# Expert gathers of a two-layer diffusion backbone: rolled rounds with staged indices, or written out with constant waits

## The chip, the cores and the metric

The kernel runs on one core of a Trainium2 chip. The metric is the device time of one execution in microseconds (us). The engines are named as in the profile: PE (matrix products), PEld (its weight loads), DVE (vector work), ACT (activations), POOL (general purpose; here it issues the gathers) and SP (it issues the plain transfers). A name with q behind it (POOLq) is the engine's sequencer.

## The reference

Two layers are applied to 128 context tokens (the prompt) and to 512 latent tokens (the sample), with the same weights. A layer is a mixer (state-space scan and differential attention in layer 0, windowed attention and pooling in layer 1) and then an expert stage. The part that the change touches is the expert stage: for each token, 8 heads pick 16 of 16384 experts each, which gives 128 rows of 1024 f32 numbers in a table u and 128 rows in a table v.

```python
def peer(h, w_q, sub_keys, u_tab, v_tab):
    ...
    s1, i1 = lax.top_k(s[:, :, 0], PEER_TOPK)
    s2, i2 = lax.top_k(s[:, :, 1], PEER_TOPK)
    cand = (s1[..., :, None] + s2[..., None, :]).reshape(t, PEER_HEADS, PEER_TOPK * PEER_TOPK)
    cidx = (i1[..., :, None] * PEER_NKEYS + i2[..., None, :]).reshape(t, PEER_HEADS, PEER_TOPK * PEER_TOPK)
    best, pos = lax.top_k(cand, PEER_TOPK)
    idx = jnp.take_along_axis(cidx, pos, axis=-1)
    gate = jax.nn.softmax(best, axis=-1)
    ...
        a = jax.nn.gelu(jnp.einsum('td,thkd->thk', xc, jnp.take(u_tab, ic, axis=0), preferred_element_type=F32))
        return jnp.einsum('thk,thkd->td', (gc * a).astype(v_tab.dtype), jnp.take(v_tab, ic, axis=0))
```

## The kernel before

Tokens lie on the 128 partitions, so there is one prompt tile and there are four sample tiles. The expert stage runs for ten pairs of layer and tile, in this order: (0, prompt), (0, sample 1 to 4), (1, prompt), (1, sample 1 to 4). They are called tiles 0 to 9 here. Each has a **u stage** and then a **v stage** of 128 rows each. A row is one indirect DMA of 512 KB: every partition receives the table row that its index names (line 1764). The rows land in a ring of eight slots in SBUF.

In the u stage DVE takes the dot product of each landed row with the tokens (line 1806, both operands in SBUF) and so frees the slot. Then ACT applies gelu (line 1842) and DVE multiplies by the gates (line 1852) into `w_all`. In the v stage the slots 0, 2, 4 and 6 go to PE, which multiplies each row with a diagonal matrix of weights that ACT has made (line 1876) and adds it up in two PSUM banks (lines 1883 and 1884). The slots 1, 3, 5 and 7 go to DVE, which multiplies and adds into `acc` (line 1895). Last, DVE adds the two sums, scales, and adds the result to `x` (lines 1964 to 1967).

POOL's program is rolled. A stage is 16 rounds of eight gathers; the first two rounds are written out and the other fourteen are a loop of seven passes. Each round first copies its eight index columns from `expert` to `islot` (line 1757) and waits for that copy; before each gather it waits until the slot's last row is used, with a wait value held in a register and an increment of `granted` (line 1763). In the v stage ACT copies eight weights per round from `w_all` to `wslot` (line 1864), and DVE's first row of a round waits for that. PE opens the two sums of a tile with a product of zeros (line 1907) and closes them with another (line 1954), and DVE clears `acc` (line 1857). On ACT, PE and DVE the rows of the v stage are written out as long as other work stands between them, and looped after that.

The other work is a chain of Python generators, `beside`: the sample's mixer of layer 0 and its routing (top-16 searches), the prompt's layer 1, then the sample's mixer and routing of layer 1. Each `piece()` emits the next step of that chain between rows, so its order against the rows is fixed when the program is written. `u_every` and `v_every` say how many rows stand between two pieces. For tiles 6 to 9 `u_every` is 128: one piece in the whole u stage, behind its rows; and `v_every` is 8. When tile 6 starts, only sample tile 1 is routed in layer 1. The other three take 15 pieces each (eight searches over 128 keys, two lists each, four over 256 candidates, three of index arithmetic), 45 in all: tile 6 takes 18 of them, tile 7 takes 18 and tile 8 takes the last 9. Gathers are issued in order, and a v row may be requested as soon as its slot is free, so POOL runs ahead across the ends of the stages by up to eight rows.

Of the kernel before, what the change touches and what calls it, by code (L numbers as in the profile page):

```python
# [53 lines left out]
ROUNDS = HK // RING  # L54
PE_ROWS = (0, 2, 4, 6)
DVE_ROWS = (1, 3, 5, 7)
DIAGS = len(PE_ROWS)
# [57 lines left out]
def build(nc, I, O):  # L115
    with ExitStack() as ctx:
# [1419 lines left out]
        u_used, v_used, diag_ready = sem("u_rows_used"), sem("v_rows_used"), sem("diagonals_ready")  # L1536
        staged, w_staged, granted = sem("indices_staged"), sem("weights_staged"), sem("slots_granted")
        acc_used, w_granted = sem("v_rows_added"), sem("weights_space_granted")
        dots_kept, sum_done, sum_read = count("dots_kept"), count("expert_sum_done"), count("expert_sum_read")
# [6 lines left out]
        aslot = view("PEER", 2176, 2 * RING)  # L1546
        islot = view("PEER", 2208, 2 * RING).bitcast(U32).rearrange("p (s n) -> p s n", s=2)
        wslot = view("PEER", 2240, 2 * RING).rearrange("p (s n) -> p s n", s=2)
        peer_rounds, peer_tiles, tiles_summed = [0], [0], [0]

        @block.tensor
        def _(pe):

            pe.sem_inc(v_used, DIAGS)

# [97 lines left out]
        def route(l, t, n, n_t):  # L1653
# [52 lines left out]
            @block.vector  # L1706
            def _(dve):
                v = nc.vector

                if l:  # L1710
                    dve.wait_ge(staged, (t + 1) * 2 * ROUNDS)
# [27 lines left out]
        def u_free(pool, j, r):  # L1739

            pool.wait_ge(u_used, r * RING + (j + 1))

        def v_free(pool, j, r):

            if j in PE_ROWS:
                pool.wait_ge(v_used, r * len(PE_ROWS) + (DIAGS + PE_ROWS.index(j) + 1))
            else:
                pool.wait_ge(acc_used, r * len(DVE_ROWS) + (DVE_ROWS.index(j) + 1))

        def gather_rounds(table, t, first, first_round, later, later_round, ready):  # L1750


            s0 = peer_rounds[0]
            peer_rounds[0] += ROUNDS
# [12 lines left out]

            @block.gpsimd
            def _(pool):
                pool.wait_ge(*ready)  # L1770

                def first_wait(j):
                    if first is not None:
                        first(pool, j, first_round)
                one_round(pool, 0, 0, first_wait)
                one_round(pool, 1, 1, lambda j: later(pool, j, later_round))
                with pool.Fori(1, ROUNDS // 2) as i:
                    for parity in range(2):
                        one_round(pool, i * 2 + parity, parity,
                                  lambda j, parity=parity: later(pool, j, i * 2 + (parity - 1 + later_round)))  # L1780
            return s0

        tables = [I["peer_u"].rearrange("l e d -> (l e) d"), I["peer_v"].rearrange("l e d -> (l e) d")]
        PAIR = 2 * RING
        NP, ND = len(PE_ROWS), len(DVE_ROWS)

        def experts(l, t, beside, u_every, v_every):
# [4 lines left out]
            k = peer_tiles[0]  # L1792
            peer_tiles[0] += 1
            s_u = gather_rounds(tables[0], t, v_free if k else None, ROUNDS * k - 1, u_free, ROUNDS * k, routed[l, t])
            s_v = gather_rounds(tables[1], t, u_free, ROUNDS * (k + 1) - 1, v_free, ROUNDS * k, routed[l, t])
# [8 lines left out]
            def dot(dve, j, arrival, kept):  # L1804
                dve.wait_ge(slot_in[j], arrival)
                nc.vector.tensor_tensor_reduce(ring[:, j, :], ring[:, j, :], h[:, t, :], 1.0, 0.0, ALU.mult, ALU.add,  # L1806
                                               kept).then_inc(u_used, 1)
            n = 0
            while n < HK and not done:
                if n % RING == 0:  # L1810
                    u_step = u_every()

                @block.vector
                def _(dve):
                    for m in range(n, n + u_step):
                        dot(dve, m % RING, 16 * (s_u + m // RING + 1), dots[:, m:m + 1])
                n += u_step
                piece()
            if n < HK:

                full_pair = -(-n // PAIR)

                @block.vector
                def _(dve):
                    for m in range(n, full_pair * PAIR):
                        dot(dve, m % RING, 16 * (s_u + m // RING + 1), dots[:, m:m + 1])
                    if full_pair * PAIR < HK:
                        with dve.Fori(full_pair, HK // PAIR) as i:
                            for m in range(PAIR):
                                dot(dve, m % RING, i * 32 + 16 * (s_u + m // RING + 1), aslot[:, m:m + 1])  # L1830
                            dve.wait_ge(u_used, i * PAIR + (HK * k + PAIR))
                            dve.wait_ge(dots_kept.sem, (i - full_pair) + dots_kept.n) if dots_kept.n else None
                            nc.vector.tensor_copy(dots[:, bass.ds(i * PAIR, PAIR)], aslot).then_inc(dots_kept.sem, 1)
                            dve.wait_ge(dots_kept.sem, (i - full_pair) + (dots_kept.n + 1))
                        dots_kept.n += HK // PAIR - full_pair

            @block.scalar
            def _(act):
                act.wait_ge(u_used, HK * (k + 1))
                if dots_kept.n:  # L1840
                    act.wait_ge(*dots_kept.now())
# [3 lines left out]
            acc = h[:, t]  # L1845

            @block.vector
            def _(dve):
                dve.wait_ge(*gelued)
                if k:  # L1850
                    dve.wait_ge(w_staged, ROUNDS * k)
# [3 lines left out]
            @block.vector  # L1855
            def _(dve):
# [213 lines left out]
```

## Time and profile before

| | |
|---|---|
| time, median of 3 runs | 5962.31 us (5957.02 to 5976.11) |
| profiled execution, span from the first to the last instruction | 5960.5 us |
| PE, DVE, ACT, POOL busy | 2762.7, 3514.5, 655.5, 3165.8 us |
| gathers | 2560, which is 1342.34 MB of the 1543.67 MB moved |
| TensorE clock granted, mean | 0.748 |

The profile gives no other time of the profiled execution than its span, which lies 1.8 us below the median of the runs. Busy counts only the instructions themselves: time between two gathers, in which POOL does nothing that the profile shows, is not in its 3165.8 us. The DMA share is the mean busy share of the core's 16 DMA engines.

### The profile page before, as it was taken

The page shows a single profiled execution, that of the slowest core. Times are in us where ns is not written, and L with a number is a line of the kernel's source. Part 1 is how long each engine was busy: PE and PEld are TensorE (multiplying, and loading weights), DVE is VectorE, ACT ScalarE, POOL GpSimd, SP SyncE. Part 2 cuts the span into 40 slices and gives each one's busy share as a digit, 9 for nine tenths or more (in the row PEclk, how much of TensorE's full clock was granted, in tenths as well). Part 3 has the DMA queues.
Part 4 walks back from the last instruction along what each step waited for, and adds up shares of the span by engine and source line. Part 5 has one row for each costly group of instructions (what it writes and reads, how often), then busy time and mean ns, then how long its engine had stood idle before and what let it go on. Part 6 is the DMA issues. An engine that isn't in the chain of part 4 may idle for free.

```text
span 5960.5 us, 37467 instructions
## 1 busy us (share of the span) xinstructions
PE 2762.7 (46%) x7984; PEld 1261.7 (21%) x7999; DVE 3514.5 (59%) x6779; ACT 655.5 (11%) x1644; POOL 3165.8 (53%) x2884
## 2 busy tenths in 40 slices
PE   7755545578503572470264164588305306216126
PEld 1343223233201111140022022343102102002002
DVE  6023565762499744558645746833677777775664
ACT  1111111230001000110010011211001001001001
POOL 0000315550177654556775776742277777777776
PEclk9767668798757886795696597698658759659569
DMA  5243546782188896898897898865389899999899
GB/s 207 81 122 111 206 96 250 249 271 76 61 300 289 281 338 231 301 333 272 315 340 287 301 341 302 311 232 210 129 307 330 302 322 327 312 324 329 305 324 333
DMA packets 462311, 1543.67 MB, mean 259 GB/s; under 512 B 48604, under 2 KB 62044, under 8 KB 457772
## 3 DMA queue, kind: packets, MB, share of 16 engines
q0 software_dynamic: 368640, 1342.34, 64.1%
q1 hardware_dynamic: 93512, 199.50, 9.9%
q8 instruction: 64, 1.05, 0.1%
q14 instruction: 95, 0.78, 0.0%
HBM read 1529.38 MB, written 12.29 MB: 259 GB/s over the span
## 4 chain that ended last, share of the span: by engine, by line
PE 25%; DMA 23%; DVE 20%; issue 15%; POOL 14%; ACT 1%; POOLq 1%; SPq 1%; DVEq 1%; ACTq 0%
POOL arena L1764 13%; DMA arena<-in_peer_v_dram,arena 9%; DVE arena L1806 6%; DMA arena<-in_peer_u_dram,arena 6%; PE ps L1610 4%; PE ps L1883 3%; PE ps L1884 3%; DMA arena<-in_ada_w_dram 3%; PE ps L661 3%; PE ps L771 2%; DVE arena L1895 2%; PE ps L313 2%; DMA arena<-in_odd_w_in_dram 2%; PE ps L810 2%; DMA arena<-in_peer_w_q_dram 1%
## 5 line engine op out<-in xcount | busy, mean ns | idle before, releaser
L1764 POOL DMA_INDIRECT arena<-in_peer_u_dram,arena x1280 | 1590.6, 1243 | 929.7 <-DVE arena L1806 438.6
L1764 POOL DMA_INDIRECT arena<-in_peer_v_dram,arena x1280 | 1401.9, 1095 | 849.4 <-PE ps L1884 301.6
L1806 DVE CUSTOM_DVE_ANT_0 arena<-arena 128x1024 f32<-128x1024 f32 x1280 | 1546.8, 1225 | 471.5 <-DMA arena<-in_peer_u_dram,arena 429.6
L1883 PE MATMUL ps<-arena 128*128 128x512 f32 x1280 | 750.4, 670 | 2076.8 <-ACT arena L1876 1591.1
L1895 DVE SCALAR_TENSOR_TENSOR arena<-arena 128x1024 f32<-128x1024 f32 x640 | 822.7, 1285 | 801.4 <-DMA arena<-in_peer_v_dram,arena 612.6
L1883 PEld LDWEIGHTS ps<-arena 128*128 128x128 f32 x1280 | 210.4, 200 | 2517.9 <-issue 1275.3
L1757 POOL COPY arena<-arena 128x8 uint32 (+1 forms) x320 | 173.3, 541 | 998.6 <-DVE arena L1730 997.3
L1884 PE MATMUL ps<-arena 128*128 128x512 f32 x1280 | 692.9, 624 | 0.0
L1876 ACT ACTIVATE arena<-arena 128x128 f32<-128x128 f32 x640 | 249.4, 401 | 1147.8 <-PE ps L1884 1145.8
L1884 PEld LDWEIGHTS ps<-arena 128*128 128x128 f32 x1280 | 257.4, 201 | 333.9 <-issue 333.9
L1610 PE MATMUL ps<-arena 128*128 128x128 f32 (+1 forms) x1024 | 291.6, 444 | 55.8 <-DMA arena<-in_peer_w_q_dram 55.8
L661 PE MATMUL ps<-arena 128*128 128x512 f32 (+1 forms) x480 | 211.8, 605 | 147.7 <-DMA arena<-in_odd_w_in_dram 108.6
L313 PE MATMUL ps<-arena 128*2 128x512 f32 x384 | 186.7, 643 | 94.3 <-DMA arena<-in_ada_w_dram 94.0
L1610 PEld LDWEIGHTS ps<-arena 128*128 128x128 f32 x1024 | 162.9, 199 | 185.9 <-issue 185.8
L685 PE MATMUL ps<-arena 128*128 128x128 f32 (+2 forms) x390 | 67.5, 321 | 261.5 <-DVE arena L1857 73.9
L1560 DVE MAX8 arena<-arena 128x8 f32<-128x128 f32 (+1 forms) x240 | 68.7, 328 | 178.0 <-ACT arena L1640 173.6
L771 PE MATMUL ps<-arena 128*128 128x512 f32 x320 | 149.6, 626 | 44.3 <-DMA arena<-in_odd_w_out_dram 29.5
L661 PEld LDWEIGHTS ps<-arena 128*128 128x128 f32 x480 | 98.8, 208 | 257.4 <-issue 255.0
L633 PE MATMUL ps<-arena 128*128 128x128 f32 x160 | 35.5, 395 | 234.3 <-DVE arena L623 234.3
L1842 ACT ACTIVATE arena<-arena 128x128 f32<-128x128 f32 x10 | 3.1, 309 | 1208.7 <-DVE arena L1806 1208.7
L685 PEld LDWEIGHTS ps<-arena 128*128 128x128 f32 (+2 forms) x390 | 53.8, 178 | 297.1 <-DVE arena L1857 74.4
L810 PE MATMUL ps<-arena 128*16 128x512 f32 (+1 forms) x256 | 114.2, 609 | 2.0 <-ACT arena L640 2.0
(230 smaller groups left out, 2610.5 us busy)
## 6 DMA issues: line engine op xcount, KB each, us to landing
arena<-in_ada_w_dram SPq DMA_DIRECT2D x24, 2048.0 KB, 11.1
arena<-in_peer_w_q_dram SPq DMA_DIRECT2D x16, 2048.0 KB, 13.6
arena<-in_peer_u_dram,arena POOLq DMA_INDIRECT x1280, 6.0
arena<-in_peer_v_dram,arena POOLq DMA_INDIRECT x1280, 6.0
arena<-in_even_w_in_dram SPq DMA_DIRECT2D x8, 2048.0 KB, 13.7
arena<-mod_rows SPq DMA_DIRECT2D x8, 1536.0 KB, 6.6
arena<-in_odd_w_in_dram SPq DMA_DIRECT2D x6, 2048.0 KB, 19.3
arena<-s_in SPq DMA_DIRECT2D x4, 2048.0 KB, 10.3
```

The costliest lines, as they stand in the source:

```text
L313: nc.tensor.matmul(bank(i)[0:2, :], cond[:, j, :], w[:, j, :], start=(j == 0), stop=False)
L661: ins = nc.tensor.matmul(bank(i)[:, 0:ncols], hT[:, k, n * P:(n + 1) * P], w[:, k, :], start=(k == 0), stop=(k == KD - 1))
L771: ins = nc.tensor.matmul(bank(i), cat(k)[:, n * P:(n + 1) * P], w[:, k, :], start=(k == 0), stop=(k == KD - 1))
L810: ins = nc.tensor.matmul(bank(i)[0:n_ch, :], hT[:, k, s:T:S], w[:, k, :], start=(k == 0), stop=(k == KD - 1))
L1610: ins = nc.tensor.matmul(bank(i)[:, 0:T], w[:, k, c * P:(c + 1) * P], hT[:, k, 0:T], start=(k == 0), stop=(k == KD - 1))
L1757: nc.gpsimd.tensor_copy(islot[:, parity], expert[:, t, bass.ds(r * RING, RING)]).then_inc(staged, 1)
L1764: nc.gpsimd.indirect_dma_start(out=ring[:, j, :], out_offset=None, in_=table, in_offset=bass.IndirectOffsetOnAxis(ap=islot[:, parity, j:j ...
L1806: nc.vector.tensor_tensor_reduce(ring[:, j, :], ring[:, j, :], h[:, t, :], 1.0, 0.0, ALU.mult, ALU.add, kept).then_inc(u_used, 1)
L1876: nc.scalar.activation(diag[:, q % DIAGS], ident, ACT.Copy, scale=wslot[:, parity, j:j + 1]).then_inc(diag_ready, 1)
L1883: nc.tensor.matmul(ps[:, BANKS], diag[:, q % DIAGS], ring[:, j, 0:512], start=False, stop=False)
L1884: nc.tensor.matmul(ps[:, BANKS + 1], diag[:, q % DIAGS], ring[:, j, 512:1024], start=False, stop=False).then_inc(v_used, 1)
L1895: nc.vector.scalar_tensor_tensor(acc, ring[:, j, :], wslot[:, parity, j:j + 1], acc, ALU.mult, ALU.add).then_inc(acc_used, 1)
```

## The change

POOL's program is written out: 128 gathers per stage, each behind one wait on a constant (the use of the row eight gathers earlier) and reading its index column from `expert` itself. The copy to `islot`, its wait, the `granted` increments and the loops are gone. ACT no longer copies weights to `wslot`; its diagonals and DVE's rows read `w_all`. The two products of zeros are gone: the first PE row opens the sums and the last one closes them. DVE's clearing of `acc` is gone: its first row writes `acc`. Rows on every engine are written out. The dot products read the same two operands in SBUF as before. `u_every` and `v_every` are asked at each step, not once per round, and tiles 6 to 9 now have a piece after every eight rows of the u stage too, so that the 45 routing pieces fall 16, 16 and 1 to tile 6 and the last 12 to the u stage of tile 7.

```diff
-            def one_round(pool, r, parity, wait_of):
-                nc.gpsimd.tensor_copy(islot[:, parity], expert[:, t, bass.ds(r * RING, RING)]).then_inc(staged, 1)
-                for j in range(RING):
-                    if j == 0:
-                        pool.wait_ge(staged, r + (s0 + 1))
-                        pool.sem_inc(granted, 1)
-                    wait_of(j)
-                    pool.sem_inc(granted, 1)
-                    nc.gpsimd.indirect_dma_start(out=ring[:, j, :], out_offset=None, in_=table,
-                                                 in_offset=bass.IndirectOffsetOnAxis(ap=islot[:, parity, j:j + 1], axis=0)
-                                                 ).then_inc(slot_in[j], 16)
...
+        def gather(table, t, done_of, ready):
+
+            first = len(rows_done)
+            rows_done.extend(done_of(m) for m in range(HK))
 
             @block.gpsimd
             def _(pool):
...
+                if ready:
+                    pool.wait_ge(*ready)
+                for m in range(HK):
+                    n = first + m
+                    if n >= RING:
+                        pool.wait_ge(*rows_done[n - RING])
+                    nc.gpsimd.indirect_dma_start(out=ring[:, n % RING, :], out_offset=None, in_=table,
+                                                 in_offset=bass.IndirectOffsetOnAxis(ap=expert[:, t, m:m + 1], axis=0)
+                                                 ).then_inc(slot_in[n % RING], 16)
+            return first
...
-            def stage_weights(act, r, parity):
-
-                if not isinstance(r, int) or ROUNDS * k + r > 1:
-                    act.wait_ge(acc_used, r * ND + ND * (ROUNDS * k - 1))
-                act.sem_inc(w_granted, 1)
-                nc.scalar.copy(wslot[:, parity], w_all[:, bass.ds(r * RING, RING)]).then_inc(w_staged, 1)
-                act.wait_ge(w_staged, r + (ROUNDS * k + 1))
...
-                for b in range(2):
-                    nc.tensor.matmul(ps[:, BANKS + b], zero_w, zeros, start=True, stop=False)
...
+                            for half in range(2):
+                                ins = nc.tensor.matmul(ps[:, BANKS + half], diag[:, q % DIAGS], ring[:, slot, half * 512:half * 512 + 512],
+                                                       start=(m == pe_rows[0]), stop=(m == pe_rows[-1]))
+                            ins.then_inc(*v_used.up())
...
+                            if m == dve_rows[0]:
+                                nc.vector.tensor_scalar(acc, ring[:, slot, :], w_all[:, m:m + 1], None, ALU.mult).then_inc(*acc_used.up())
...
-            experts(1, t, beside, lambda: HK, lambda: RING)
+            experts(1, t, beside, lambda: RING, lambda: RING)
```

## Rows read from the trace of the kernel before

**Rows 1.** Windows by stage. Columns: us, busy by engine, granted clock, DMA share, GB/s.

```profile
630.50:1616.50 986.00, 617.23 (x1991) 325.42 (x1994) 527.46 (x1201) 173.68 (x407) 320.36 (x288) 0.81 0.53 176
1616.50:1845.50 229.00, 0.00 (x0) 0.00 (x0) 205.87 (x467) 1.59 (x2) 176.41 (x145) 0.50 0.86 291
1845.50:2692.80 847.30, 463.54 (x1178) 181.43 (x1180) 501.63 (x1092) 89.64 (x256) 475.60 (x433) 0.80 0.83 297
2692.80:2929.10 236.30, 3.40 (x7) 1.00 (x8) 179.24 (x278) 1.59 (x2) 173.62 (x144) 0.51 0.84 284
2929.10:3126.50 197.40, 129.42 (x250) 44.95 (x251) 84.45 (x70) 28.73 (x81) 145.68 (x144) 0.95 0.94 340
3126.50:3390.00 263.50, 63.83 (x177) 33.93 (x177) 183.88 (x297) 14.79 (x27) 158.81 (x145) 0.62 0.81 291
3587.70:3823.80 236.10, 96.39 (x368) 65.38 (x368) 182.13 (x342) 31.40 (x76) 163.69 (x145) 0.63 0.87 308
3823.80:4274.50 450.70, 342.21 (x1095) 172.87 (x1096) 201.79 (x430) 82.17 (x204) 146.56 (x145) 0.88 0.54 187
4274.50:4486.30 211.80, 0.00 (x0) 0.00 (x0) 153.92 (x249) 0.00 (x0) 161.98 (x145) 0.50 0.90 313
4486.30:4691.60 205.30, 133.87 (x251) 47.46 (x252) 148.58 (x322) 31.27 (x84) 153.61 (x145) 0.91 0.92 327
4691.60:4908.40 216.80, 4.41 (x10) 1.18 (x9) 161.91 (x271) 0.00 (x0) 162.51 (x144) 0.52 0.88 310
4908.40:5113.80 205.40, 133.66 (x250) 46.42 (x251) 148.82 (x322) 31.17 (x84) 152.50 (x145) 0.91 0.93 327
5113.80:5328.00 214.20, 4.83 (x11) 1.36 (x10) 161.95 (x271) 0.00 (x0) 163.02 (x145) 0.52 0.90 313
5328.00:5532.10 204.10, 129.94 (x251) 45.28 (x252) 126.85 (x194) 31.38 (x84) 150.44 (x145) 0.93 0.93 330
5532.10:5750.80 218.70, 3.93 (x10) 1.12 (x9) 159.67 (x255) 0.00 (x0) 168.63 (x145) 0.52 0.89 307
5750.80:5943.70 192.90, 126.54 (x248) 43.73 (x248) 84.04 (x72) 28.74 (x81) 143.99 (x143) 0.96 0.94 344
```

**Rows 2.** Groups of instructions: busy us, mean ns, idle before, releasers.

```profile
L1757 POOL COPY arena<-arena 128x8 uint32 (+1 forms) x320 | 173.3, 541 | 998.6 <-DVE arena L1730 997.3
L1864 ACT COPY arena<-arena 128x8 f32<-128x8 f32 (+1 forms) x160 | 31.4, 196 | 84.1 <-DVE arena L1895 59.3 <-DVE arena L1852 24.5
```

**Rows 3.** Timeline of POOL in a u stage: start, us, instruction, idle before.

```profile
5260.73 0.94 POOL L1764 DMA_INDIRECT arena<-in_peer_u_dram,arena  x1 [0.31 <-issue]
5261.66 0.37 POOL L1757 COPY arena<-arena 128x8 uint32 x1
5263.01 1.02 POOL L1764 DMA_INDIRECT arena<-in_peer_u_dram,arena  x1 [0.98 <-POOL arena L1757]
```

**Rows 4.** Timelines of POOL beside DVE's dot products.

```profile
5257.14 1.23 DVE L1806 CUSTOM_DVE_ANT_0 arena<-arena 128x1024 f32<-128x1024 f32 x1 [0.71 <-DMA arena<-in_peer_u_dram,arena]
5257.54 1.64 POOL L1764 DMA_INDIRECT arena<-in_peer_u_dram,arena  x1 [0.30 <-issue]
...
5549.72 1.99 POOL L1764 DMA_INDIRECT arena<-in_peer_u_dram,arena  x1 [0.30 <-issue]
```

**Rows 5.** Window with the densest gathers of a v stage, columns as in Rows 1.

```profile
3075.00:3100.00 25.00, 17.85 (x36) 6.10 (x36) 11.03 (x9) 3.71 (x11) 18.45 (x21) 1.00 0.97 378
```

**Rows 6.** Waits over the span: us in total, times, longest.

```profile
POOL arena L1757 <- DVE arena L1730: 997.3, 3, 628.9
DVE arena L1895 <- ACT arena L1864: 129.8, 9, 26.9
```

**Rows 7.** Timeline of the end of tile 9.

```profile
5948.26 1.28 DVE L1895 SCALAR_TENSOR_TENSOR arena<-arena 128x1024 f32<-128x1024 f32 x1 [1.21 <-DMA arena<-in_peer_v_dram,arena]
...
5948.86 0.60 PE L1954 MATMUL ps<-arena 128*128 128x512 bf16 x2
```

**Rows 8.** Timeline of DVE in tile 2's u stage.

```profile
2156.02 1.22 DVE L1806 CUSTOM_DVE_ANT_0 arena<-arena 128x1024 f32<-128x1024 f32 x1 [11.56 <-issue]
```

More of the change, by code:

```diff
@@ L1768, in _ @@
+        tables = [I["peer_u"].rearrange("l e d -> (l e) d"), I["peer_v"].rearrange("l e d -> (l e) d")]
+        rows_done = []
+        def gather(table, t, done_of, ready):
+            first = len(rows_done)
+            rows_done.extend(done_of(m) for m in range(HK))
             @block.gpsimd
             def _(pool):
[L1770 to L1784, printed above, removed]
@@ L1791, in experts @@
                 next(beside)
[L1792 to L1795, printed above, removed]
+            acc = h[:, t]
+            u0, v0, a0 = u_used.n, v_used.n, acc_used.n
+            pe_rows = [m for m in range(HK) if on_pe(m)]
+            dve_rows = [m for m in range(HK) if not on_pe(m)]
+            first_u = gather(tables[0], t, lambda m: (u_used.sem, u0 + m + 1), routed[l, t])
+            first_v = gather(tables[1], t, lambda m: (v_used.sem, v0 + pe_rows.index(m) + 1) if on_pe(m)
+                             else (acc_used.sem, a0 + dve_rows.index(m) + 1), None)
             alone = object()
@@ L1802, in piece @@
                     done = True
[L1804 to L1807, printed above, removed]
             n = 0
-            while n < HK and not done:
-                if n % RING == 0:
-                    u_step = u_every()
+            while n < HK:
+                u_step = min(8 if done else u_every(), HK - n)
                 @block.vector
@@ L1815, in _ @@
                     for m in range(n, n + u_step):
-                        dot(dve, m % RING, 16 * (s_u + m // RING + 1), dots[:, m:m + 1])
+                        slot = (first_u + m) % RING
+                        dve.wait_ge(*landed(first_u + m))
+                        nc.vector.tensor_tensor_reduce(ring[:, slot, :], ring[:, slot, :], acc, 1.0, 0.0, ALU.mult, ALU.add,
+                                                       dots[:, m:m + 1]).then_inc(*u_used.up())
                 n += u_step
                 piece()
[L1819 to L1835, printed above, removed]
             @block.scalar
             def _(act):
-                act.wait_ge(u_used, HK * (k + 1))
-                if dots_kept.n:
-                    act.wait_ge(*dots_kept.now())
+                act.wait_ge(*u_used.now())
                 nc.scalar.activation(dots, dots, ACT.Gelu_apprx_tanh).then_inc(*act_did.up())
             gelued = act_did.now()
-            acc = h[:, t]
             @block.vector
@@ L1899, in _ @@
                 act.wait_ge(*weighted)
[L1900 to L1912 removed]
+            @block.vector
+            def _(dve):
+                dve.wait_ge(*weighted)
+            n = 0
+            while n < HK:
+                step = min(8 if done else v_every(), HK - n)
+                rows = range(n, n + step)
                 @block.scalar
                 def _(act):
[L1916 removed]
+                    for m in rows:
+                        if on_pe(m):
+                            q = diag_ready.n
+                            if q >= DIAGS:
+                                act.wait_ge(v_used.sem, q - DIAGS + 1)
+                            nc.scalar.activation(diag[:, q % DIAGS], ident, ACT.Copy, scale=w_all[:, m:m + 1]).then_inc(*diag_ready.up())
                 piece()
@@ L1951, in _ @@
-            @block.tensor
-            def _(pe):
-                for b in range(2):
-                    nc.tensor.matmul(ps[:, BANKS + b], zero_w, zeros, start=False, stop=True).then_inc(*sum_done.up())
-            in_banks = sum_done.now()
+                    for m in rows:
+                        if not on_pe(m):
+                            slot = (first_v + m) % RING
+                            dve.wait_ge(*landed(first_v + m))
+                            if m == dve_rows[0]:
+                                nc.vector.tensor_scalar(acc, ring[:, slot, :], w_all[:, m:m + 1], None, ALU.mult).then_inc(*acc_used.up())
+                            else:
+                                dve.wait_ge(*acc_used.now())
+                                nc.vector.scalar_tensor_tensor(acc, ring[:, slot, :], w_all[:, m:m + 1], acc, ALU.mult, ALU.add).then_inc(*acc_used.up())
@@ L1959, in _ @@
             def _(dve):
-                dve.wait_ge(*in_banks)
-                dve.wait_ge(acc_used, ND * ROUNDS * (k + 1))
+                dve.wait_ge(*v_used.now())
+                dve.wait_ge(*acc_used.now())
                 for half in range(2):
```

106 lines of the change are left out of this document (16 added, 90 removed).

## The prediction

> **What bounds the kernel now.** The page's totals mislead: no engine is busy for more than six tenths of the span. So I cut the span into stages, each from the first gather of one table to the first gather of the next, and read the busy times there [rows 1]. The reader is to add to POOL's busy time what lies between its instructions. Then come the groups (what a staging copy costs) [rows 2], the timeline of POOL (what lies around that copy, and what lengthens a gather) [rows 3, 4], the densest window (what the transfers can do) [rows 5], the waits [rows 6], and two short timelines (the end of the last sum; a stall of DVE) [rows 7, 8].
>
> The timeline gives POOL's fixed idle times: 0.30 us between two gathers and 0.98 us between the copy and the gather behind it [rows 3]. A stage has 112 of the first and 16 of the second: 33.6 + 15.7 = 49.3 us. POOL's busy time plus 49.3 against the stage's length [rows 1]: tile 8's u stage 163.0 + 49.3 = 212.3 of 214.2, its v stage 199.7 of 204.1; tile 6's u stage 211.3 of 211.8; tile 9's v stage 193.3 of 192.9; tile 1's u stage 225.7 of 229.0; tile 3 222.9 of 236.3 and 195.0 of 197.4. There POOL never rests: it is the bound in twelve stages (both of tiles 3, 6, 7, 8, 9, the u stage of tile 1, and the v stage of tile 4, whose row would repeat tile 3's). In tile 0 it is 320.4 + 98.6 = 419 of 986, in tile 5's v stage 195.9 of 450.7: there PE, at 617.2 and 342.2 us busy, and the order of the mixer work set the end. Between lie tile 5's u stage (213.0 of 236.1), tile 4's (208.1 of 263.5), and the three stages from 1845.5 (475.6 + 147.9 = 623.5 of 847.3).
>
> **Part 1, the staging copy.** A round loses the copy, 0.541 us on average [rows 2], and 0.98 - 0.30 = 0.68 us, since the gather behind it keeps the ordinary gap [rows 3]. That is 1.22 us a round, 19.5 us a stage, 390 us over 320 rounds. If POOL were everywhere the bound and nothing stood behind it, that would be the gain. Three things stand behind it.
>
> First, the transfers. At 0.94 share the last v stage moves 344 GB/s, and the densest window 378 GB/s at 0.97 [rows 1, 5]. A row of 524288 bytes at 378 GB/s takes 1.387 us, a stage 177.5 us. POOL alone would need 192.9 - 19.5 = 173.4 us in tile 9's v stage. So the transfers take over there. I take 184 us (365 GB/s), between 195.1 us at the 344 GB/s that a whole stage has shown and 177.5 us at the window's rate, nearer to the latter, as a deeper queue should raise the share.
>
> Second, the dot products. A gather that starts during a dot product lasts longer: the one at 5257.54 ends at 5259.18, 0.81 us behind the end of the dot at 5258.37, and beside back-to-back dots it takes 1.99 us [rows 4], where an undisturbed one takes 0.94 us [rows 3]. This is still so afterwards, and a faster supply makes dots denser: 128 dots of 1.23 us are 157 us, 0.74 of a 214 us stage and 0.80 of a 195 us one. The gather's mean excess in tile 8's u stage is 163.0/128 - 0.94 = 0.33 us (copies included, some 0.07), so 0.26 us; 0.06/0.74 more of it is 0.02 us a row, 2.7 us. I give u stages without other work 14 us of the 19.5; bounds 0 and 19.5.
>
> The Trainium skill, "SBUF — State Buffer", section "Who interferes with whom", says that a vector instruction with both inputs in SBUF blocks a GpSimd instruction that reads SBUF until it ends. The trace agrees: 0.81 us behind the dot's end [rows 4]. By it, as by the row, this tax stays, for the index column is still read from SBUF.
>
> Third, DVE. The 45 routing pieces move. Tile 6's v stage has DVE at 148.6 us where tile 9's has 84.0 [rows 1]: 64.6 us for 17 pieces, 3.8 us each. 16 pieces in tile 6's u stage add 61 us to 153.9: 215 us of DVE, above the 192 us that POOL would then need. Tile 1's u stage is such a stage today: DVE 205.9 us of 229.0. I take 220 us for tile 6 and, with 12 pieces (46 us on 161.9), 214 us for tile 7. In exchange tile 7's and 8's v stages lose their pieces and come down to 184 us like tile 9's; tile 6's v stage keeps its 17 and comes to 190 us (205.3 less 15).
>
> **The sum over tiles 6 to 9.** Before: 211.8 + 205.3 + 216.8 + 205.4 + 214.2 + 204.1 + 218.7 + 192.9 = 1669.2 us [rows 1]. After: 220 + 190 + 214 + 184 + 200 + 184 + 201 + 184 = 1577. Gain 92 us.
>
> **The other stages.** Tile 3 u: 14. Tile 3 v and tile 4 v: 197.4 to 184, 27 together. Tile 1 u: DVE has 229.0 - 205.9 = 23 us of slack, POOL 3; I take 10. Tile 5 u: 8 and tile 4 u: 6, where POOL has 23 and 55 us of slack (bounds 0 and 19.5). The three stages from 1845.5 give 20 of 58.5: POOL rests there 224 us of 847, behind weight loads and mixer steps, which keep their order. Tile 0 and tile 5's v stage: 4 each; the 368 us of POOL's waits for the routing beyond the first 628.9 us [rows 6] belong to PE and DVE and stay. Together 93 us.
>
> **Parts costed at nothing.** ACT's 160 weight copies, 31.4 us [rows 2], lie beside landings. DVE rows waited 129.8 us for them, 9 times [rows 6], while ACT stood behind mixer work; these are stretches that PE bounds, and the diagonals of the even slots stay behind the same ACT work, so that the ring fills all the same. Without that cover it is a gain of at most 129.8 us. The products of zeros close a sum beside DVE's last row: they end at 5949.46 and it at 5949.54 [rows 7]; without that cover they are 0.60 us a tile. DVE's clearing lies in the turn from u to v, when v rows are already being requested. Bounds of these: 0 and 20 us. The new waits on constants stand on POOL alone, and behind a waiting gather there are only later gathers, which have waited for the same slots until now.
>
> **Sum.** 92 + 93 = 185 us, 3.1%. 5960.5 - 185 = 5775.5 of span; with the 1.8 us between span and median, 5777 us.
>
> **Rivals.**
>
> *The transfers are the bound at 344 GB/s* (0.18). For it: the share is already 0.94 in v stages, 0.90 in u stages [rows 1]. Against it: 378 GB/s in a window [rows 5]. Then a stage can't go under 195 us: tiles 3, 4 and 9 gain nothing in v (36 us less than forecast), tiles 6 to 8 11 us less each, the beside stages about nothing more than half. 185 - 36 - 28 - 15 = 106 us: 5856 us. The Trainium skill, "SBUF — State Buffer", section "A bandwidth-pool intuition that's wrong (but worth ruling out)", puts HBM to one core at about 358 GB/s; an estimate from that page is 187 us a stage, and the window at 378 GB/s does not hold to it.
>
> *The saving comes through whole* (0.16). If routing and mixer stages give what the bound stages do, and the rate goes to 378 GB/s, the twelve stages give 12 x 17 = 204 and the eight others 8 x 10 = 80 us: 284 us, 5678 us.
>
> *The gap before a gather grows* (0.10, the other side). Now the sequencer meets its waits ahead of time, apart from the gather. If a gather that carries its wait can't be prepared ahead, each has the gap of one that follows a drained queue: 0.98 us in place of 0.30 [rows 3]. It would cost 0.68 us a row against 0.15 saved; it decides from a gap of 0.45 us. Over twelve stages of 128 rows 0.53 us is 814 us: 6776 us. Against it: a gather that waits for nothing but the one before it is ready in 0.30 us, and the slot has mostly been free for long; no row here shows a gather that carries a wait.
>
> *Code supply* (0.05). DVE once stood 11.56 us with no releaser, in written-out code [rows 8]; that instructions came late is a guess. With POOL's and the last v rows written out there is more of it, and 16 stalls of that size would eat the gain: 5962 us.
>
> *The routing pieces clog tiles 6 and 7's u stages* (0.08): dots back to back hold POOL at 1.99 + 0.30 us a gather [rows 4], so tile 6 goes to 245 and tile 7 to 235 us: 185 - 46 = 139 us, 5823 us.
>
> The likeliest, 0.43, has its own range of 5725 to 5825 us. What no change means is 0.3% here, 18 us. From the cases: faster 0.85 (the likeliest, the transfer bound, the whole saving and the clogged stages), same 0.05 (code supply), slower 0.10 (the gap). The range for 8 in 10 goes from the whole saving to the transfer bound with a margin, 5665 to 5885 us.
>
> **What would show it.** No copy on POOL, the gap before gathers 0.30 us everywhere; stages without pieces at 180 to 202 us; the v stages' share at 0.96 or more and over 355 GB/s; gathers' mean in u stages not under 1.20 us; tile 6's u stage longer than before, with DVE above 210 us in it; tile 0 unchanged. I am wrong if the gap grows, if v stages stay at 344 GB/s, or if the mixer stages shift by more than 20 us either way.

## The result, and the profile after

The changed kernel takes 5663.61 us (median of 4, 5644.93 to 5682.41) against 5966.02 us: ratio 0.9493, 95% interval 0.9456 to 0.9529. It is 302 us faster where 185 us were forecast, and 1.4 us under the lower end of the range. The execution that was profiled has a span of 5680.6 us, 280 us less than before.

The stages were cut as before, from the first gather of one table to the first gather of the next. The windows of the changed kernel, in the same columns as [rows 1]:

```profile
634.70:1061.30 426.60, 224.35 (x768) 131.02 (x768) 254.14 (x616) 55.98 (x87) 166.44 (x128) 0.72 0.62 210
1061.30:1606.60 545.30, 396.64 (x1220) 196.39 (x1220) 272.08 (x587) 115.66 (x304) 155.15 (x128) 0.88 0.45 153
1606.60:1826.30 219.70, 0.00 (x0) 0.00 (x0) 203.62 (x467) 1.59 (x2) 175.69 (x128) 0.50 0.87 301
...
2656.00:2860.10 204.10, 1.98 (x4) 0.68 (x4) 177.44 (x277) 1.59 (x2) 152.36 (x128) 0.52 0.90 326
2860.10:3033.10 173.00, 122.28 (x245) 42.56 (x246) 84.46 (x74) 25.68 (x65) 131.91 (x129) 0.97 1.01 389
3033.10:3294.30 261.20, 65.65 (x180) 34.53 (x179) 183.05 (x296) 14.78 (x27) 164.18 (x128) 0.62 0.81 293
3294.30:3465.20 170.90, 123.24 (x247) 42.76 (x248) 84.10 (x72) 25.68 (x65) 131.53 (x128) 0.97 1.01 393
3465.20:3692.50 227.30, 97.02 (x377) 65.92 (x375) 182.45 (x343) 31.41 (x76) 162.34 (x128) 0.64 0.88 321
3692.50:4147.30 454.80, 343.99 (x1086) 174.32 (x1084) 200.80 (x431) 77.76 (x187) 146.36 (x128) 0.87 0.54 186
4147.30:4372.60 225.30, 0.00 (x0) 0.00 (x0) 203.96 (x467) 1.59 (x2) 181.29 (x128) 0.50 0.87 293
4372.60:4562.10 189.50, 127.38 (x247) 45.08 (x248) 145.72 (x322) 27.28 (x67) 143.80 (x129) 0.93 0.95 353
4562.10:4790.00 227.90, 4.87 (x11) 1.43 (x9) 207.16 (x441) 1.59 (x2) 180.98 (x128) 0.52 0.87 295
4790.00:4956.30 166.30, 121.91 (x245) 42.11 (x245) 83.15 (x72) 25.69 (x65) 126.61 (x128) 0.97 1.02 402
4956.30:5145.10 188.80, 5.92 (x12) 2.00 (x12) 159.56 (x254) 0.00 (x0) 146.46 (x128) 0.53 0.96 357
5145.10:5314.40 169.30, 122.99 (x247) 42.72 (x248) 83.49 (x72) 25.69 (x65) 130.21 (x129) 0.97 1.01 395
5314.40:5491.50 177.10, 4.80 (x10) 1.35 (x8) 158.38 (x252) 0.00 (x0) 136.18 (x129) 0.52 0.99 380
5491.50:5662.90 171.40, 122.84 (x246) 42.92 (x247) 84.46 (x74) 25.69 (x65) 131.01 (x128) 0.96 1.00 390
```

The last eight rows are tiles 6 to 9. Against [rows 1] the reader sees three things. The v stages without routing pieces are 166 to 173 us, with a DMA share of 1.00 or more and 389 to 402 GB/s. POOL and the transfers are both near a limit there: POOL's busy time and 38.4 us of gaps (128 of 0.30 us) make 165 to 170 us of each, so that POOL hardly rests; and at 410 GB/s, the most that any stretch of 100 us moves in the traces of this case, a stage takes 164 us. The u stages without pieces (tiles 3, 8, 9: 204.1, 188.8, 177.1 us) fell by 32, 25 and 42 us, more than the 19.5 us that a stage's copies and gaps come to. And the u stages of tiles 6 and 7, into which the routing pieces moved, are longer than before: 225.3 and 227.9 us for 211.8 and 216.8. The three stages between 1826.30 and 2656.00, not shown, last 829.7 us (847.3 before).

Why a u stage with pieces is long shows in the timeline of the changed kernel's tile 6. DVE comes back from a routing piece, finds landed rows and takes their dots back to back; the gathers beside them last 1.98 us instead of 0.94:

```profile
4167.84 1.23 DVE L1782 CUSTOM_DVE_ANT_0 arena<-arena 128x1024 f32<-128x1024 f32 x1 [0.27 <-DVE arena L1553]
4168.29 1.59 POOL L1742 DMA_INDIRECT arena<-in_peer_u_dram,arena  x1 [0.30 <-issue]
...
4170.14 1.22 DVE L1782 CUSTOM_DVE_ANT_0 arena<-arena 128x1024 f32<-128x1024 f32 x1
4170.18 1.98 POOL L1742 DMA_INDIRECT arena<-in_peer_u_dram,arena  x1 [0.30 <-issue]
```

In a u stage without pieces gathers and dots fall into step instead. In tile 9 of the changed kernel most gathers start late in a dot, end 0.82 us behind its end, and so are lengthened by only some 0.04 us:

```profile
5439.62 0.98 POOL L1742 DMA_INDIRECT arena<-in_peer_u_dram,arena  x1 [0.30 <-issue]
5439.85 1.22 DVE L1782 CUSTOM_DVE_ANT_0 arena<-arena 128x1024 f32<-128x1024 f32 x1
5440.91 0.98 POOL L1742 DMA_INDIRECT arena<-in_peer_u_dram,arena  x1 [0.30 <-issue]
5441.13 1.22 DVE L1782 CUSTOM_DVE_ANT_0 arena<-arena 128x1024 f32<-128x1024 f32 x1
```

Of the 128 gathers of this stage 22 last over 1.05 us; in the same stage of the kernel before it was 78 of 128.

Two windows of 25 us and one of 100 us inside v stages of the changed kernel show how fast the transfers can be, which [rows 5] did not:

```profile
4875.00:4900.00 25.00, 19.23 (x40) 6.59 (x39) 12.53 (x10) 4.02 (x10) 19.06 (x20) 1.00 1.03 410
3375.00:3400.00 25.00, 18.82 (x39) 6.39 (x38) 12.85 (x10) 4.02 (x10) 19.02 (x20) 1.00 1.03 412
3376.00:3476.00 100.00, 73.39 (x148) 25.07 (x148) 52.00 (x43) 13.49 (x35) 75.78 (x78) 1.00 1.03 410
```

### The profile page after: what moved, and what is told of

Same layout as the page of the kernel before. It is cut to its first block, busy times and chain, and to the rows that moved or that the text cites. A ratio compares the mean times of both kernels' runs of the same rounds, so it can differ in the third digit from the quotient of the medians.

```text
span 5680.6 us, 30327 instructions
## 1 busy us (share of the span) xinstructions
PE 2732.4 (48%) x7959; PEld 1250.6 (22%) x7959; DVE 3485.0 (61%) x6769; ACT 621.3 (11%) x1480; POOL 3035.8 (53%) x2564
## 4 chain that ended last, share of the span: by engine, by line
POOL 27%; PE 25%; DVE 20%; DMA 14%; issue 11%; ACT 1%; SPq 1%; DVEq 1%; POOLq 0%; ACTq 0%
POOL arena L1742 27%; DVE arena L1782 5%; PE ps L1832 5%; PE ps L1599 5%; DMA arena<-in_peer_v_dram,arena 4%; PE ps L659 3%; PE ps L769 3%; DMA arena<-in_ada_w_dram 3%; PE ps L311 2%; DVE arena L1846 2%; PE ps L808 2%; DMA arena<-in_odd_w_in_dram 2%; DMA arena<-in_peer_u_dram,arena 1%; PE ps L869 1%; DMA arena<-in_peer_w_q_dram 1%
## 5 line engine op out<-in xcount | busy, mean ns | idle before, releaser
L1742 POOL DMA_INDIRECT arena<-in_peer_u_dram,arena x1280 | 1645.3, 1285 | 1853.3 <-DVE arena L1717 1004.3
L1832 PE MATMUL ps<-arena 128*128 128x512 f32 x2560 | 1298.1, 634 | 1944.2 <-ACT arena L1818 882.9
L1782 DVE CUSTOM_DVE_ANT_0 arena<-arena 128x1024 f32<-128x1024 f32 x1280 | 1533.4, 1224 | 268.7 <-DMA arena<-in_peer_u_dram,arena 216.1
L1846 DVE SCALAR_TENSOR_TENSOR arena<-arena 128x1024 f32<-128x1024 f32 x630 | 809.4, 1285 | 711.5 <-DMA arena<-in_peer_v_dram,arena 661.6
L769 PE MATMUL ps<-arena 128*128 128x512 f32 x320 | 151.2, 631 | 46.6 <-DMA arena<-in_odd_w_out_dram 32.0
L748 DVE TENSOR_TENSOR arena<-ps,arena 128x512 f32<-128x512 f32 x20 | 13.8, 692 | 173.1 <-PE ps L769 173.1
L1782 DVE DVE_READ_ACCUMULATOR2_ANT arena<- 128x1 f32 x1280 | 105.1, 82 | 0.0
L683 PEld LDWEIGHTS ps<-arena 128*128 128x128 f32 (+2 forms) x390 | 54.9, 180 | 222.9 <-ACT arena L1472 69.1
```

Source lines behind the costliest of these rows:

```text
L683: ins = nc.tensor.transpose(bank(i)[:, q * P:q * P + k], src, ident[0:k, 0:k])
L769: ins = nc.tensor.matmul(bank(i), cat(k)[:, n * P:(n + 1) * P], w[:, k, :], start=(k == 0), stop=(k == KD - 1))
L1742: nc.gpsimd.indirect_dma_start(out=ring[:, n % RING, :], out_offset=None, in_=table, in_offset=bass.IndirectOffsetOnAxis(ap=expert[:, t, m ...
L1782: nc.vector.tensor_tensor_reduce(ring[:, slot, :], ring[:, slot, :], acc, 1.0, 0.0, ALU.mult, ALU.add, dots[:, m:m + 1]).then_inc(*u_used. ...
L1832: ins = nc.tensor.matmul(ps[:, BANKS + half], diag[:, q % DIAGS], ring[:, slot, half * 512:half * 512 + 512], start=(m == pe_rows[0]), sto ...
L1846: nc.vector.scalar_tensor_tensor(acc, ring[:, slot, :], w_all[:, m:m + 1], acc, ALU.mult, ALU.add).then_inc(*acc_used.up())
```

## The experiments

The experiments ran in three groups (1 to 4, 5 to 7, and 8), each on one chip with new runs of the kernel before, whose medians were 5961, 5953 and 5964 us; beside the changed kernel it was 5966. A ratio is to the kernel before of the same group, and an interval is 95%. Differences in microseconds to the changed kernel compare medians of different groups: its own interval is as wide as 0.4% either way, 22 us. Windows and timelines are of one profiled execution each.

**1. POOL's part alone (pool_only).** In the kernel before, only the gathers are written out.

```diff
-                nc.gpsimd.tensor_copy(islot[:, parity], expert[:, t, bass.ds(r * RING, RING)]).then_inc(staged, 1)
...
-                    pool.sem_inc(granted, 1)
...
+                for r in range(ROUNDS):
+                    for j in range(RING):
+                        if r:
+                            later_wait(pool, j, r)
...
+                        m = r * RING + j
+                        nc.gpsimd.indirect_dma_start(out=ring[:, j, :], out_offset=None, in_=table,
+                                                     in_offset=bass.IndirectOffsetOnAxis(ap=expert[:, t, m:m + 1], axis=0)
```

> The kernel before, with POOL's program alone written out: no copy to islot, constant waits, index columns from the table; weights for ACT, products of zeros, clearing and the order of the routing pieces stay. Theory A (POOL's rounds were the whole cause): all of the 302 us comes, and as the routing pieces stay late, at least as much: 5610 to 5670 us, gathers as in the changed kernel (v stages without pieces about 171 us, u stages 177 to 190 us). Theory B (the copied weights, their waits and the loops of the other engines carried a good part): 5750 us or more.

Measured: 5641.82 us, ratio 0.9475 (0.943 to 0.9519). The whole gain is in POOL's program. Weights, products of zeros, clearing and loops of the other engines together show nothing clear of the noise: experiment 7, which has all of these and the pieces in the same places, has the ratio 0.9439. Tile 0's u stage lasts 446.0 us here, as before; tile 6's, with late pieces, lasts 169.4 us.

**2. The copy back (copy_back).** The changed kernel, with the copy and its wait ahead of every eight gathers.

```diff
+                    if m % RING == 0:
+                        nc.gpsimd.tensor_copy(islot[:, par], expert[:, t, m:m + RING]).then_inc(*staged.up())
+                        pool.wait_ge(*staged.now())
...
-                                                 in_offset=bass.IndirectOffsetOnAxis(ap=expert[:, t, m:m + 1], axis=0)
+                                                 in_offset=bass.IndirectOffsetOnAxis(ap=islot[:, par, m % RING:m % RING + 1], axis=0)
```

> The changed kernel with the copy of eight index columns to islot and its wait back before every eight gathers, all still written out with constant waits. Theory A (the copy and the gap behind it): the time returns to 5930 to 6000 us, with the gap of 0.98 us behind each copy and v stages back at 193 us. Theory B (loops, waits held in registers, increments of granted): it stays under 5780 us.

Measured: 5837.41 us, ratio 0.9804 (0.9753 to 0.9854): 174 us above the changed kernel (185 by the ratios), between both theories, and neither holds. The timeline of POOL in its tile 8's v stage shows a part of it:

```profile
5315.00 1.01 POOL L1748 DMA_INDIRECT arena<-in_peer_v_dram,arena  x1 [0.30 <-PE ps L1838]
5316.01 0.20 POOL L1744 COPY arena<-arena 128x8 uint32<-128x8 uint32 x1
5316.49 0.96 POOL L1748 DMA_INDIRECT arena<-in_peer_v_dram,arena  x1 [0.27 <-POOL arena L1744]
```

The copy costs 0.20 us here (0.58 on average in tile 9's u stage, beside dots), and the gap behind it is 0.27 us, not 0.98 as in [rows 3]. Windows of the same kernel, tile 9's two stages: the v stage keeps its speed, the u stage loses 32 us against 177.1.

```profile
5389.10:5598.00 208.90, 4.66 (x10) 1.35 (x8) 160.08 (x256) 0.00 (x0) 168.39 (x145) 0.52 0.91 323
5598.00:5768.70 170.70, 124.38 (x246) 42.99 (x247) 82.83 (x70) 25.69 (x65) 132.40 (x143) 0.96 1.01 389
```

So the copy is dear mostly in u stages: those of tiles 3, 8 and 9 are together 76 us longer than in the changed kernel, the v stages of tiles 3, 4 and 6 to 9 together 24 us, 13 of them in tile 6. In tile 9's u stage POOL's busy time grew by as much as the stage, and the step of gathers and dots is lost: 65 of 127 gathers last over 1.05 us, where 22 of 128 did without the copy. What made every v stage slow before (193 to 205 us) is something else. This profiled execution took 5788 us, 49 less than the median, and its stages show 107 us of the 174.

**3. Late pieces (late_pieces).**

```diff
-            experts(1, t, beside, lambda: RING, lambda: RING)
+            experts(1, t, beside, lambda: HK, lambda: RING)
```

> The changed kernel with one piece per u stage in tiles 6 to 9, as in the kernel before. Theory A: tile 6's and 7's u stages, 225 and 228 us in the changed kernel, fall to about 185 us each, and the v stages of tiles 6 to 8 rise to 190, 190 and 180 us: some 50 us less in all, 5600 to 5630 us. Rival (the pieces cost the same wherever they stand): within 15 us of the changed kernel.

Measured: 5611.56 us, ratio 0.9427 (0.9382 to 0.9473), 52 us under the changed kernel (39 by the ratios, whose intervals overlap a little: 0.9456 is the lower end of the changed kernel's). Windows of its tile 6 and 7: the u stages are 60 and 41 us shorter, the v stages of tiles 7 and 8, which have pieces again, 27 and 19 us longer. Over tiles 6 to 9 the stages come to 1447 us for 1516. Tile 6's u stage is 20 us under the 185 expected.

```profile
4121.40:4286.30 164.90, 0.00 (x0) 0.00 (x0) 151.48 (x245) 0.18 (x1) 125.89 (x128) 0.50 1.01 399
4286.30:4477.60 191.30, 128.67 (x248) 44.81 (x248) 149.17 (x325) 28.56 (x68) 144.68 (x128) 0.93 0.95 353
4477.60:4664.40 186.80, 3.97 (x8) 1.35 (x8) 160.02 (x268) 0.00 (x0) 143.90 (x128) 0.53 0.96 357
4664.40:4857.40 193.00, 125.41 (x248) 43.33 (x248) 149.12 (x325) 28.55 (x68) 146.04 (x128) 0.95 0.95 350
```

**4. Dots that read the tokens from PSUM (psum_dot).** The two banks that the v stage sums in are free in the u stage.

```diff
+            held = ps[:, BANKS:BANKS + 2].rearrange("p b n -> p (b n)")
...
+                link(dve, dve_did, nc.vector.tensor_copy(held, h[:, t, :]))
...
-                        nc.vector.tensor_tensor_reduce(ring[:, slot, :], ring[:, slot, :], acc, 1.0, 0.0, ALU.mult, ALU.add,
+                        nc.vector.tensor_tensor_reduce(ring[:, slot, :], ring[:, slot, :], held, 1.0, 0.0, ALU.mult, ALU.add,
```

> The changed kernel, but each tile's tokens are copied to two PSUM banks ahead of its u stage and the dot products read them there, so that DVE has one input in SBUF. Theory A (a dot with both inputs in SBUF holds up a gather): gathers beside dots last 0.94 us like undisturbed ones, tiles 3, 8 and 9 have u stages of 166 to 175 us (204, 189 and 177 us in the changed kernel), tiles 6 and 7 about 210 us: 5550 to 5600 us. Rival (gathers are long in u stages because the transfers push back): mean gather stays over 1.1 us there and the time within 20 us of the changed kernel.

Measured: 5563.68 us, ratio 0.9341 (0.9297 to 0.9384), 100 us under the changed kernel (91 by the ratios). Tile 8's u stage is 167.0 us, tile 9's 166.6, tile 6's 211.7 (225.3). Tile 3's is 184.8 us, over the 175 expected; DVE is busy for 175 us of it. The groups of this kernel: gathers of u last 954 ns on average, where the changed kernel's last 1285.

```profile
L1742 POOL DMA_INDIRECT arena<-in_peer_u_dram,arena x1280 | 1220.8, 954 | 2132.0 <-DVE arena L1717 1002.6 <-DVE arena L1787 900.4 <-issue 208.4
```

**5. Copy and increments (copy_granted), and increments alone (granted).** The changed kernel again; the first has the copy of experiment 2 as well, and one more increment behind its wait. The increment stands ahead of each gather.

```diff
                     if n >= RING:
                         pool.wait_ge(*rows_done[n - RING])
+                    pool.sem_inc(granted, 1)
```

> The changed kernel with the copy before every eight gathers and also the increment of granted before each gather, written out. In the run with the copy alone the gap behind the copy was 0.27 us, v stages stayed at 167 to 179 us and only u stages rose to 209 us. Theory C (the gap of 0.98 us is POOL's sequencer working through increments that it can't do while the copy is awaited): the gap returns to 0.9 us or more, v stages without pieces go to 185 to 195 us, the time to 5900 to 5980 us. Rival (loops and register waits made the gap): gap under 0.4 us, the time as with the copy alone, 5837 us.

> The changed kernel with the increment of granted before each gather and no copy. Theory C: the sequencer runs ahead, so the increments are hidden, gaps stay 0.30 us and the time within 20 us of the changed kernel, 5640 to 5690 us. Rival (each increment costs by itself): stages longer by 10 us or more each, 5800 us or above.

Measured with both: 5952.82 us, ratio 0.999 (0.9967 to 1.0014), the time of the kernel before. With the increments alone: 5684.89 us, ratio 0.9566 (0.9527 to 0.9605), 21 us above the changed kernel by the medians and 44 by the ratios, with intervals that just meet; its profiled execution is 6 us shorter than the changed kernel's. Whether increments alone cost anything is not shown; they do not cost the 10 us a stage of the rival. POOL's timeline with both, in tile 8's v stage, shows the long gap of [rows 3] again, without a loop or a register in it:

```profile
5518.74 1.03 POOL L1745 COPY arena<-arena 128x8 uint32<-128x8 uint32 x1
5520.68 0.96 POOL L1751 DMA_INDIRECT arena<-in_peer_v_dram,arena  x1 [0.91 <-POOL arena L1745]
```

and the windows of its tile 9 are near those of before (211.6 and 192.5 us; 218.7 and 192.9 in [rows 1]):

```profile
5532.40:5744.00 211.60, 3.97 (x8) 1.36 (x8) 159.18 (x256) 0.00 (x0) 162.90 (x144) 0.52 0.90 319
5744.00:5936.50 192.50, 128.51 (x248) 44.56 (x248) 82.88 (x71) 25.68 (x65) 144.37 (x143) 0.95 0.95 346
```

The traces also record when the sequencer makes an increment. With increments alone it makes the next one while a gather still runs (at 5600.73, in a gather from 5600.48 to 5601.49). With both, the copy ends at 5519.77, increments follow at 5519.81, 5519.90 and 5520.47, and the gather starts at 5520.68. So the wait for the copy takes the sequencer's lead away, and then the increments stand in the way.

**6. The copy beside PSUM dots (copy_psum).** Experiments 2 and 4 in one kernel.

```diff
+                        nc.gpsimd.tensor_copy(islot[:, par], expert[:, t, m:m + RING]).then_inc(*staged.up())
+                        pool.wait_ge(*staged.now())
...
+                link(dve, dve_did, nc.vector.tensor_copy(held, h[:, t, :]))
```

> The changed kernel with the copy back and with the dot products reading the tokens from PSUM. Theory D (in u stages a copy costs 20 to 30 us because it is a further read of SBUF by POOL that has to wait for a dot, and unsettles the order of gathers and dots): with one SBUF input per dot the copy costs only its own 0.2 us, u stages of tiles 8 and 9 at 167 to 173 us, 5560 to 5600 us in all. Rival (the copy costs in u stages whatever the dots read): u stages of tiles 8 and 9 at 185 us or more, 5650 us or above.

Measured: 5620.01 us, ratio 0.9443 (0.9412 to 0.9474). The u stages of tiles 8 and 9 are 168.2 and 166.6 us: there the copy costs nothing once the dots have one input in SBUF, as theory D has it. The time missed its range by 20 us and is 56 us above experiment 4, since some v stages were longer (tile 3's 190.1 us for 170.3, tile 8's 191.8 for 168.1, where experiment 2 had 177.1; tile 4's was not longer). In the v stage DVE's rows still have two operands in SBUF; why these stages and not the others is open.

**7. u_every once per round (pace_round).** Experiment 3, with the step held for eight rows.

```diff
-                u_step = min(8 if done else u_every(), HK - n)
+                if n % RING == 0:
+                    held_step = u_every()
+                u_step = min(8 if done else held_step, HK - n)
```

> The changed kernel with late routing pieces (5612 us), and u_every asked once per eight rows as in the kernel before. Theory E: tile 0's u stage, 447 us in the kernel before and with POOL's part alone, 427 us in all with u_every asked at each step, returns to 445 to 448 us, and the time rises by 15 to 30 us, to 5625 to 5645 us, the time of POOL's part alone. Rival (it is the missing waits on copied weights or products of zeros that give the 20 us): tile 0's u stage stays at 427 us and the time at 5612 us.

Measured: 5625.52 us, ratio 0.9439 (0.9389 to 0.9489). The ratio can't tell it from experiment 3. The windows can: tile 0's u stage is 443.1 us, its v stage 535.6 us (426.8 and 545.2 in experiment 3). So asking at each step takes 16 us off the u stage and puts 10 on the v stage.

**8. The kernel before with PSUM dots (before_psum), and the changed one with both helpful edits (psum_late).** The edit of experiment 4 in the kernel before, where PE's opening products also wait for the gelu; and experiments 3 and 4 together.

```diff
+                pe.wait_ge(*gelued)
                 if k:
                     pe.wait_ge(*sum_read.now())
```

> The kernel before, rolled as it is, with the dots reading the tokens from PSUM. Theory D with C (in u stages the rounds' copy and gap cost 0.98 + 0.2 us each, and the rest is waiting for dots): u stages without pieces at 128 x 0.94 + 49.3 + 3 = 173 us instead of 212 to 219, v stages unchanged at 193 to 205 us, 5680 to 5740 us. Rival (the dots hold POOL up only when it is written out): u stages over 200 us, 5900 us or more.

> The changed kernel with both edits that helped it: dots reading the tokens from PSUM (5564 us alone) and one routing piece per u stage in tiles 6 to 9 (5612 us alone). If the transfers are now the floor: u stages of tiles 6 to 9 at 165 to 170 us each (212, 211, 167, 167 us with PSUM alone), v stages of tiles 6 to 8 back at about 190 us, 5535 to 5560 us. Rival (both edits cure the same loss in full): not below 5564 us.

Measured for before_psum: 5701.73 us, ratio 0.9548 (0.9514 to 0.9581). The edit of one operand gives the rolled kernel 262 us, where the whole change gives 302. Windows of its tile 9: 175.0 us in the u stage against 218.7 in [rows 1], and the v stage, which the edit does not touch, unchanged at 192.7.

```profile
5317.50:5492.50 175.00, 3.37 (x8) 1.05 (x7) 158.55 (x254) 0.00 (x0) 123.90 (x144) 0.52 0.99 381
5492.50:5685.20 192.70, 126.18 (x250) 43.71 (x250) 84.93 (x74) 28.74 (x81) 142.26 (x143) 0.96 0.95 347
```

Measured for psum_late: 5510.51 us, ratio 0.9235 (0.9203 to 0.9267), the best of all, 25 us better than the expected range; the two edits cure different losses. Its windows for tiles 6 and 9 (both stages each):

```profile
4069.80:4232.90 163.10, 0.00 (x0) 0.00 (x0) 150.08 (x244) 0.10 (x1) 119.76 (x129) 0.50 1.01 400
4232.90:4426.40 193.50, 125.97 (x248) 43.78 (x248) 151.18 (x327) 28.56 (x68) 144.19 (x128) 0.94 0.94 351
...
5150.80:5316.80 166.00, 4.85 (x11) 1.41 (x9) 156.23 (x251) 0.00 (x0) 120.28 (x128) 0.52 1.01 400
5316.80:5487.50 170.70, 123.76 (x246) 43.23 (x247) 86.51 (x76) 25.69 (x65) 127.80 (x128) 0.95 1.01 397
```

In tiles 6 to 9 two kinds of stage remain: those of 163 to 171 us, and the v stages with routing in them, 193 to 194 us. In the u stages of the first kind the landings set the pace. POOL's busy time and gaps are 158.7 of tile 9's 166.0 us, and the dots start 1.28 us apart, though DVE takes them every 1.15 us when rows lie ready (4167.84 to 4170.14, two dots, in the timeline of the result). A row in 1.28 us is 410 GB/s:

```profile
5200.27 1.22 DVE L1787 CUSTOM_DVE_ANT_0 arena<-arena,ps 128x1024 f32<-128x1024 f32 x1
5200.60 0.93 POOL L1742 DMA_INDIRECT arena<-in_peer_u_dram,arena  x1 [0.31 <-issue]
5201.55 1.22 DVE L1787 CUSTOM_DVE_ANT_0 arena<-arena,ps 128x1024 f32<-128x1024 f32 x1
5201.84 0.94 POOL L1742 DMA_INDIRECT arena<-in_peer_u_dram,arena  x1 [0.30 <-DVE arena L1787]
```

Whether this is the rate of the DMA engines, of the memory, or of a ring of eight slots, no run separates.

## Why the prediction was wrong

The direction and the place were right: experiment 1 shows that POOL's program holds the whole gain, and experiments 2 and 5 that it is the round's copy together with the increments. POOL as the bound in twelve stages was right in the main, though tile 3's u stage, at 222.9 of 236.3 us, had 13 us of rest that the prediction passed over. The time was outside the range because two savings in the sum were too small. Measured from stage to stage the gain is 285 us, against 185 in the sum; 5 us of it are lost ahead of the first gather and behind the last.

**The transfer cap (the step that failed).** I took 184 us for a v stage without pieces, at 365 GB/s, and 177.5 us as its lower bound, from the fastest window before [rows 5]. Five such stages came to 173.0, 170.9, 166.3, 169.3 and 171.4 us: 69 us under the forecast, all beyond my bound. "So the transfers take over there" is the sentence that failed. The window of 378 GB/s was not the transfers' rate: POOL set the pace there too. The DMA share did not tell: from the last v stage before to the window of 412 GB/s it rose by a tenth (0.94 to 1.03) and the rate by a fifth (344 to 412); why is not shown. Had I put no cap at all, POOL's own 173.4 us for tile 9's v stage would have stood, and 171.4 was measured. The trace of before had the answer in other places, where gathers and plain weight loads ran together (window of the kernel before, columns as in [rows 1]):

```profile
3600.00:3625.00 25.00, 11.66 (x24) 5.59 (x24) 20.12 (x33) 1.38 (x3) 20.06 (x16) 0.58 1.03 400
```

The 358 GB/s of the Trainium skill, "SBUF — State Buffer", section "A bandwidth-pool intuition that's wrong (but worth ruling out)", do not hold for this run of one core: whole stages moved 400.

**The dots' tax in u stages.** I gave these stages 14 us of the 19.5, with 19.5 as the bound. Tiles 3, 8 and 9 gained 32, 25 and 42 us: 53 us more than forecast. I had priced the copy by its own duration and gap only, and expected the gathers' excess over 0.94 us to grow a little. In tile 8's u stage it fell from 0.26 to 0.20 us a gather, in tile 9's from 0.32 to 0.12. Experiments 2, 4 and 6 show why: with the copy back, tile 9's u stage is 32 us longer though the copy's gap is only 0.27 us, and with the tokens in PSUM the copy costs nothing there. It is not that more gathers meet a dot: in tile 9's u stage 119 of 128 start in one without the copy and 107 of 127 with it. But without it 98 start in the last 0.3 us of a dot, where it costs little, and with it only 45 (40 of 128 in the kernel before). What brings the engines back into step is not shown. That a tax would remain was right: over all u stages the mean gather is 1285 ns with both inputs in SBUF, and 954 ns with one, worth 100 us. The Trainium skill, "SBUF — State Buffer", section "Who interferes with whom", has the rule that experiment 4 bears out: it names two SBUF inputs, and with one the wait is gone.

**What the gap is.** I read 0.98 us as the price of a copy that is waited for. Experiment 5 shows that it is a product of two things: a wait that drains the sequencer's lead, and the increments of `granted` behind it. The copy alone is 174 us over the changed kernel, increments alone 21 us, which is not clear of the noise, and both 289 us. The sum did not suffer, as the change removes both; an engineer who had removed only one would have been misled by it.

**The routing pieces.** The forecast of a loss was right and too small: tiles 6 and 7's u stages came to 225 and 228 us for 220 and 214, 19 us more. The rival of clogged stages had the mechanism (1.98 us gathers beside dots in a row, as the timeline above shows) and put it at 245 and 235. Against late pieces, the early ones cost some 50 us in all (experiment 3; with the tokens in PSUM it is 53 us, 5563.68 less 5510.51).

**The other stages.** Tile 1's u stage gave 9 us (10 forecast), the three stages behind it 18 (20), tile 5's u stage 9 (8), tile 4's 2 (6), tile 5's v stage -4 (4). Tile 0 gave 14 for 4: its u stage fell by 21 and its v stage rose by 7, which experiment 7 puts down, for the most part, to `u_every` being asked at each step. I had seen that edit and given it no term.

**The parts costed at nothing** show no cost clear of the noise: POOL's part alone has the ratio 0.9475, and the whole change with pieces and pace as in the kernel before (experiment 7) 0.9439, with overlapping intervals. That bounds them to some tens of us; it does not show them to be nothing.

**The rivals.** The saving in full at 5678 us came closest, and it too was slow by 14 us, with the same cap of 378 GB/s in it. The gap before a gather did not grow: a gather that carries its wait shows 0.30 us. No stall of the size of [rows 8] multiplied: DVE's idle time without a releaser before the dots is 11.3 us in all, for 11.6 before, and with everything written out the instruction queue q14 has 99 packets for 95.

## What to carry to other kernels

A transfer rate that was read while another engine set the pace is a lower bound of what the transfers can do, even at a share of 0.97; for the far end of a range take the fastest window of any transfers in the trace. Two engines that hold each other up can fall into a step that costs almost nothing, and a small instruction between them can break it: its price is then that of the lost step. Where one engine issues gathers beside vector work, look at the second operand first: moving it to PSUM gave the rolled kernel 262 us. And price such an instruction in an issuing engine's stream by what it makes late, not by its own duration: a wait that takes the sequencer's lead away turns everything behind it from free into paid.

## What the runs showed of the hardware

- Indirect gathers of 512 KB moved 399 to 402 GB/s over the fastest stages shown here, 410 GB/s over 100 us and 412 GB/s over 25 us, at a DMA share of 1.01 to 1.03.
- A gather takes 0.94 us on POOL, and up to 1.98 us beside back-to-back dot products with both operands in SBUF; with one operand in PSUM the mean of 1280 gathers was 954 ns. The dot product itself was no slower (1218 ns against 1224). A gather that started 0.16 us before the end of such a dot lasted 0.98 us.
- An increment ahead of each of 2560 gathers cost nothing clear of the noise when POOL's sequencer ran ahead (21 us by the medians), and 115 us when a copy was awaited every eight gathers (5952.82 less 5837.41).
